# First unit of the feed-forward products: three sums ahead of the next operands, GpSimd held there; first norm: a buffer for every square, the second part's squares added by GpSimd

## The diff under test

**In the units.** A helper `product_sum` does what `summed` did. In unit 0 of each layer the sums for i = 1, 2 and 3 leave the loop: those for i = 1 and 2 now stand between `operand_lo(0, 5)` and `operand_lo(0, 6)`, that for i = 3 behind `operand_lo(0, 6)`, all ahead of `operand_lo(1, 0)`. GpSimd, before the weight sums of unit 1, waits for `operand_lo(0, 5)` and no longer for `operand_lo(0, 3)`.

**In the first norm.** Every square has its own buffer (`first_squares`), so `square` waits for no sum. VectorE adds the squares of part 0 and GpSimd those of part 1, behind the root of part 0. The table copies move from the head of VectorE's list to places behind `mean_square(0, 0)` and `diagonal(0, 0)`. ScalarE's chunk 0 comes ahead of part 1's squares, four of which move behind the high parts of part 0; chunks 1, 2, 3 follow k = 1, 3, 5 where it was 1, 5, 7. The idle products go from 7 and 8 to 2 and 4. TensorE's `norm_sum(0, 1)` moves behind chunk 2, `norm_spread(0, 1)` behind chunk 3, and on VectorE `mean_square(0, 1)` comes ahead of the last low part of part 0.

```diff
+        first_squares = home("first_squares", [P, KD, NTOK], F32, "act")
...
 # tensor
                 if L == 0:
-                    unread_products(7)
+                    unread_products(2)
                     norm_sum(0, 0)
-                    unread_products(8)
+                    unread_products(4)
                     norm_spread(0, 0)
                     unread_products(4)
...
-                        if (p, k) == (0, 0):
+                        if (p, k) == (0, 0 if L else 2):
                             norm_sum(0, 1)
-                        if (p, k) == (0, 2):
+                        if (p, k) == (0, 2 if L else 3):
                             norm_spread(0, 1)
 # scalar
                     if first:
                         act.wait_ge(x0_in[4 * p + k // 2].sem, 16)
-                    elif q:
+                        act.activation(first_squares[:, k, PARTS[p]], x_sb[:, k, PARTS[p]], ACT.Square, scale=D ** -0.5).then_inc(squared.sem, 1)
+                        return
+                    if q:
...
                     for k in range(KD):
                         square(0, k, 0)
+                    first_part(0)
                     for k in range(4):
-                        square(0, k, 1)
-                    first_part(0)
-                    for k in range(4, KD):
                         square(0, k, 1)
                     for k in range(KD):
                         norm_hi(0, 0, k)
-                        if k in (1, 5, 7):
-                            first_part({1: 1, 5: 2, 7: 3}[k])
+                        if k < 4:
+                            square(0, 4 + k, 1)
+                        if k in (1, 3, 5):
+                            first_part((k + 1) // 2)
 # gpsimd
-                    sum_squares(0, 0, [(k, 0) for k in range(1, KD - 1)])
                     root(0, 0, 0)
+                    for k in range(1, KD - 1):
+                        total = square_sum[:, PARTS[1]]
+                        pool.wait_ge(squared.sem, square_at(True, k, 1) + 1)
+                        pool.drain()
+                        pool.tensor_tensor(total, first_squares[:, 0, PARTS[1]] if k == 1 else total, first_squares[:, k, PARTS[1]], ALU.add).then_inc(square_summed.sem, 1)
                     root(0, 0, 1)
...
-                    pool.wait_ge(lo_made.sem, lo_made.at(L, made_by(s - 1, 3)))
+                    pool.wait_ge(lo_made.sem, lo_made.at(L, made_by(s - 1, 3 if s > 1 else 5)))
 # vector
-            dve.wait_ge(tab_done.sem, DH)
-            for h in (0, 2, 1, 3):
-                dve.tensor_copy(bvec[:, h, 0:SEQ], ps[:, h, :])
-            dve.tensor_copy(bvec[:, :, SEQ:NTOK], ps[:, 4, :].rearrange("p (h n) -> p h n", h=DH)).then_inc(tab_late.sem, 1)
...
                 if L == 0:
+                    for k in range(1, KD - 1):
+                        sum_first(k)
                     mean_square(0, 0)
-                    sum_first(1)
+                    table_out(0)
+                    table_out(2)
                     diagonal(0, 0)
-                    sum_first(2)
+                    table_out(1)
+                    table_out(3)
+                    dve.tensor_copy(bvec[:, :, SEQ:NTOK], ps[:, 4, :].rearrange("p (h n) -> p h n", h=DH)).then_inc(tab_late.sem, 1)
+                    scaled(0, 0, 0)
                     first_low(0)
-                    for k in (3, 4, 5):
-                        sum_first(k)
-                    scaled(0, 0, 0)
-                    sum_first(6)
                     for k in range(KD):
                         if k + 1 < KD:
                             scaled(0, 0, k + 1)
                         rest(0, 0, k)
-                        if k in (1, 5, 7):
-                            first_low({1: 1, 5: 2, 7: 3}[k])
-                mean_square(0, 1)
-                diagonal(0, 1)
+                        if k in (1, 3, 5):
+                            first_low((k + 1) // 2)
+                        if k == 6:
+                            mean_square(0, 1)
+                    diagonal(0, 1)
...
                 operand_lo(0, 5)
+                dve.wait_ge(first_out.sem, first_out.at(L, 1))
+                product_sum(0, 1, part[0][:, :], sg[:, 0, second])
+                dve.drain()
+                product_sum(0, 2, part[1][:, :], part[0][:, :])
+                dve.drain()
                 operand_lo(0, 6)
+                product_sum(0, 3, part[1][:, :], part[1][:, :])
...
-                        if i == 1:
+                        if i == 1 and s:
...
-                        if i == 2 and kind == "in":
+                        if i == 2 and kind == "in" and s:
...
-                        if i == 3 and kind == "in":
+                        if i == 3 and kind == "in" and s:
```

More of the change, by code:

```diff
@@ L994, in norm_sum @@
                     pe.wait_ge(squared.sem, squared.at(L, 2 * KD * q + square_at(first, KD - 1, p) + 1))
-                    if first and p:
+                    if first and not p:
                         pe.wait_ge(first_summed.sem, KD - 2)
@@ L998, in norm_sum @@
                         pe.wait_ge(square_summed.sem, square_summed.at(L, 2 * (KD - 2) * q + summed_at(first, KD - 2, p) + 1))
+                    last_squares = first_squares[:, KD - 1, :] if first else squares[:, 1, :]
                     for n, t in enumerate(PART_TILES[p]):
-                        for k, rows in enumerate((square_sum[:, t * P:(t + 1) * P], squares[:, 1, t * P:(t + 1) * P])):
+                        for k, rows in enumerate((square_sum[:, t * P:(t + 1) * P], last_squares[:, t * P:(t + 1) * P])):
                             mm = pe.matmul(ps[:, norm_banks(q, L, p)[0], 2 * n:2 * n + 2], rows, cst("ones", 0, 2), start=k == 0, stop=k == 1)
@@ L1656, in square @@
                     if k >= 2:
-                        if first and p:
-                            act.wait_ge(first_summed.sem, max(1, k - 2))
-                        else:
-                            act.wait_ge(square_summed.sem, square_summed.at(layer, 2 * (KD - 2) * q + summed_at(first, max(1, k - 2), p) + 1))
+                        act.wait_ge(square_summed.sem, square_summed.at(layer, 2 * (KD - 2) * q + summed_at(first, max(1, k - 2), p) + 1))
                     act.activation(squares[:, k % 2, PARTS[p]], x_sb[:, k, PARTS[p]], ACT.Square, scale=D ** -0.5).then_inc(squared.sem, 1)
@@ L2319, in sum_first, with table_out @@
                 def sum_first(k):
-                    a = square_sum[:, PARTS[1]]
-                    dve.wait_ge(squared.sem, square_at(True, k, 1) + 1)
+                    a = square_sum[:, PARTS[0]]
+                    dve.wait_ge(squared.sem, square_at(True, k, 0) + 1)
                     dve.drain()
-                    dve.tensor_tensor(a, squares[:, 0, PARTS[1]] if k == 1 else a, squares[:, k % 2, PARTS[1]], ALU.add).then_inc(first_summed.sem, 1)
+                    dve.tensor_tensor(a, first_squares[:, 0, PARTS[0]] if k == 1 else a, first_squares[:, k, PARTS[0]], ALU.add).then_inc(first_summed.sem, 1)
+                def table_out(h):
+                    dve.wait_ge(tab_done.sem, DH)
+                    dve.tensor_copy(bvec[:, h, 0:SEQ], ps[:, h, :])
                 if L == 0:
+                    for k in range(1, KD - 1):
+                        sum_first(k)
                     mean_square(0, 0)
-                    sum_first(1)
+                    table_out(0)
+                    table_out(2)
                     diagonal(0, 0)
-                    sum_first(2)
+                    table_out(1)
+                    table_out(3)
+                    dve.tensor_copy(bvec[:, :, SEQ:NTOK], ps[:, 4, :].rearrange("p (h n) -> p h n", h=DH)).then_inc(tab_late.sem, 1)
+                    scaled(0, 0, 0)
                     first_low(0)
-                    for k in (3, 4, 5):
-                        sum_first(k)
-                    scaled(0, 0, 0)
-                    sum_first(6)
                     for k in range(KD):
@@ L2339, in _ @@
                         rest(0, 0, k)
-                        if k in (1, 5, 7):
-                            first_low({1: 1, 5: 2, 7: 3}[k])
-                mean_square(0, 1)
-                diagonal(0, 1)
+                        if k in (1, 3, 5):
[3 more added lines that the diff above has]
+                    diagonal(0, 1)
+                else:
+                    mean_square(0, 1)
+                    diagonal(0, 1)
                 scaled(0, 1, 0)
@@ L2757, in t_lo, with product_sum @@
                     dve.tensor_tensor(th_lo[:, slot, :, :], src, th_hi[:, slot, :, :].bitcast(F32), ALU.subtract).then_inc(th_split.sem, 1)
+                def product_sum(s, i, dst, a):
+                    dve.wait_ge(w_used.sem, w_used.at(L, used_by(s, i)))
+                    return dve.tensor_tensor(dst, a, ps[:, product_bank(s, i), 0:HALF], ALU.add).then_inc(part_made.sem, 1)
                 def operand_lo(s, i):
@@ L2830, in summed @@
                     def summed(dst, a, i):
```

(3 more changed lines are left out.)

## The program it belongs to

```python
h = rms(x, norm_mix)
x = x + (gates * branches(h)) @ w_o
h2 = rms(x, norm_ffn)
gt, up = split(h2 @ w_ffn_in, 2)      # 1024 x 5632
x = x + (silu(gt) * up) @ w_ffn_out   # 2816 x 1024
```

## The kernel as it stood

| what | value |
|---|---|
| median of three runs | 2117.38 us (2116.64 to 2120.63) |
| profiled execution, its own time | 2117.41 us |
| its span from first to last instruction | 2115.6 us |
| TensorE busy (matmul) | 2073.4 us, 98% |
| VectorE busy | 1536.2 us, 73% |
| ScalarE busy | 1161.2 us, 55% |
| GpSimd busy | 529.4 us, 25% |
| chain that ended last | TensorE 78%, VectorE 11%, ScalarE 4% |

### Its profile

How to read it: one execution, slowest core, us unless ns; L and a number is a source line. 1 busy time by engine, 2 the same in 40 slices (tenths; PEclk the granted TensorE clock), 3 DMA queues, 4 the chain that set the end, 5 groups by cost and what they waited for, 6 DMA issues and landing times.

```text
span 2115.6 us, 40337 instructions
## 1 busy us (share of the span) xinstructions
PE 2073.4 (98%) x14418; PEld 1936.3 (92%) x14418; DVE 1536.2 (73%) x3307; ACT 1161.2 (55%) x2565; POOL 529.4 (25%) x415
## 2 busy tenths in 40 slices
PE   8999999999999999999999999999999999999999
PEld 7998868888998999999999987788889989999999
DVE  5467877646848989898645678766477599898984
ACT  4236776566434666566432467665663356566652
POOL 1120030200021554445211200203000234544450
PEclk9999999999999999999999999999999999999999
DMA  5224224233330232222322331341424312222232
GB/s 195 92 85 139 90 79 134 78 94 131 124 120 31 78 103 71 90 76 92 109 99 83 116 117 68 102 139 60 148 78 130 110 44 77 91 75 95 71 105 76
DMA packets 95605, 205.97 MB, mean 97 GB/s; under 512 B 21232, under 2 KB 50544, under 8 KB 95088
## 3 DMA queue, kind: packets, MB, share of 16 engines
q1 hardware_dynamic: 95408, 203.40, 29.5%
HBM read 179.41 MB, written 23.95 MB: 96 GB/s over the span
## 4 chain that ended last, share of the span: by engine, by line
PE 78%; DVE 11%; ACT 4%; DVEq 3%; issue 2%; POOL 1%; DMA 0%; SPq 0%; ACTq 0%
PE ps L1092 15%; PE ps L1018 9%; PE ps L1579 9%; PE ps L1581 9%; PE ps L1580 9%; PE ps L1038 7%; PE ps L1104 5%; DVE op_lo L2764 3%; PE ps L1269 2%; PE ps L1289 2%; PE ps L1165 2%; PE ps L1210 1%; DVEq L2239 1%; PE ps L1383 1%; DVEq L2845 1%
## 5 line engine op out<-in xcount | busy, mean ns | idle before, releaser
L2246 DVE TENSOR_TENSOR w_lo<-raw,w_hi 128x1024 fp32r<-128x1024 f32 (+4 forms) x128 | 146.0, 1141 | 168.3 <-ACT w_hi L1625 163.8
L1092 PE MATMUL ps<-h_hi,w_hi 128*128 128x320 f32 x768 | 246.0, 320 | 0.0
L1092 PE MATMUL ps<-h_hi,w_lo 128*128 128x320 f32 x768 | 237.3, 309 | 0.0
L1092 PE MATMUL ps<-h_lo,w_hi 128*128 128x320 f32 x768 | 237.2, 309 | 0.0
L1625 ACT ACTIVATE w_hi<-raw 128x1024 fp32r<-128x1024 f32 (+4 forms) x128 | 125.8, 983 | 197.2 <-PE ps L1018 115.1
L2199 POOL TENSOR_TENSOR rsq<-ssq,mhalf 128x12 f32<-128x12 f32 (+3 forms) x56 | 117.0, 2090 | 418.8 <-DVE ssq L2358 359.2
L1579 PE MATMUL ps<-th_hi,op_hi 128*128 128x320 f32 x640 | 202.2, 316 | 15.0 <-DVE part L2832 15.0
L2764 DVE TENSOR_TENSOR op_lo<-w_sums,op_hi 128x512 fp32r<-128x512 f32 (+1 forms) x256 | 186.8, 730 | 17.0 <-ACT op_hi L1625 2.6
L1581 PE MATMUL ps<-th_hi,op_lo 128*128 128x320 f32 x640 | 199.1, 311 | 0.0
L1580 PE MATMUL ps<-th_lo,op_hi 128*128 128x320 f32 x640 | 199.0, 311 | 0.0
L1625 ACT ACTIVATE op_hi<-w_sums 128x512 fp32r<-128x512 f32 (+1 forms) x256 | 147.6, 588 | 89.1 <-PE ps L1581 75.7
(11 more groups left out here) (415 smaller groups left out, 6211.2 us busy)
## 6 DMA issues: line engine op xcount, KB each, us to landing
raw<-in_weights SPq DMA_DIRECT2D x176, 512.0 KB, 3.5
raw<-in_weights SPq DMA_DIRECT2D x72, 384.0 KB, 3.0
gates<-gst SPq DMA_DIRECT2D x72, 160.0 KB, 1.8
g<-gates SPq DMA_DIRECT2D x12, 960.0 KB, 6.8
ktb<-in_cache_fox_kt SPq DMA_DIRECT2D x16, 384.0 KB, 4.7
vc<-in_cache_fox_v SPq DMA_DIRECT2D x16, 384.0 KB, 3.7
out_y_t<-x_sb SPq DMA_DIRECT2D x12, 320.0 KB, 2.2
raw<-in_weights SPq DMA_DIRECT2D x8, 416.0 KB, 3.1
```

The source lines that it names most:

```text
L1092: mm = pe.matmul(ps[:, 5, 0:HALF], w[:, kk * P:(kk + 1) * P], h_pair[x][:, kk, half * HALF:(half + 1) * HALF], start=kk == 0 and n == 0, s ...
L2246: return dve.tensor_tensor(low[:, 0:width], raw[raw_slot(c)][:, 0:width], high[:, 0:width].bitcast(F32), ALU.subtract)
```

## Timing with the edit

The edit hardly moved the run time (+0.22%).

| | kernel before | changed kernel |
|---|---|---|
| median, runs beside each other | 2116.24 us (2114.78 to 2120.63, 9 runs) | 2121.58 us (2120.41 to 2123.95, 9 runs) |
| profiled execution, its span | 2117.41, 2115.6 us | 2121.74, 2120.0 us |

The ratio is 1.0022, with a 95% interval of 1.0011 to 1.0032: 4.7 us slower by the ratio and 5.3 by the medians, just over the 0.2% bound. The forecast was 2119.4 us; 2121.58 lies 0.02 us inside the upper end of the range, on the side to which I gave a chance of 0.12. The forecast was 2.0 us above the kernel before, so the change costs over twice what it said. That the time is in the range at all is in part luck: the median of the kernel before came out 1.1 us lower beside it (2116.24) than the 2117.4 from which I had added up. The two profiled executions differ by 4.33 us. I read where in the same order as before.

The account below looks back on a forecast made before the run. TensorE, busy nearly throughout, was taken to wait chiefly behind VectorE's `part` sums (15.0 us) and low parts of h (4.6 us). 2117.41 + 2.2 (start) - 0.2 (units) = 2119.4 us, range 2115.2 to 2121.6.

Parts of the forecast that it names:

- The hole of the units moves and does not go: Units: TensorE's 4.22 us wait ahead of (0,5) becomes 5.8 ahead of (1,3), clock low behind; 0.1 us saved per layer.
- The lead of 0.6 us from the hold: Units: with GpSimd's weight sums started later, VectorE reaches low part (1,3) 0.6 us earlier, bounds zero to 1.6.
- The start up to the first product: First norm: first product at 21.0 us against 23.03, 2.0 us ahead.
- The turns: VectorE and GpSimd waiting for each other's whole SBUF instructions; first product 2.0 us ahead, 3.6 without them.
- TensorE's list from there to part 1: Start: first product to part 1's first takes 15.8 us, formerly 13.07; part 1 starts at 36.85, 0.75 later.
- The clock behind it: Start: low clock behind the new 2.9 us hole ahead of part 1 costs 1.5 us, between 0 and 1.5.
- clock stays low longer: Rival, units: all 24 matmuls of (1,3) and (1,4) run slow, 1.4 us more per layer, 2122.2 us; chance 0.12.
- The estimate without turns: Start without GpSimd delaying VectorE: +1.15 us, whole 2118.4; chance 0.27 shared with the clock staying up.

Follow-up runs that it names:

- sums ahead of the pair work: Kernel before with the units' edits alone, and unit 0's sums for i = 5 and 6 also put ahead of VectorE's pair work: 2121.0 us, ratio 1.0016.
- the start alone: Kernel before with only the change's first-norm edits, units as before: 2121.22 us, ratio 1.0023.
- placement put back: Changed kernel with `norm_sum(0, 1)` behind chunk 0 and `norm_spread(0, 1)` behind chunk 2 again: 2118.73 us, ratio 1.0002 to the kernel before.
- two variants of the units: Kernel before with the units' edits, plus sums 5 and 6 ahead of the pair work (2121.0 us) or 16 idle products ahead of (1,3) (2116.88 us).

## Looking back

### Why the prediction came out as it did

Its steps, in its own order:

- *The hole of the units moves and does not go.* Right in the profiled execution: no wait ahead of (0,5), 5.82 us ahead of (1,3) (forecast 5.8), a low clock behind it, 0.1 us a layer. As a price of the edit it is too good: over ten layers the stretch is 0.35 us longer than before, not 0.1 shorter. That VectorE's list is the bound fits the sums ahead of the pair work (3.4 + 3.2 us).
- *The lead of 0.6 us from the hold.* Low part (1,3) starts 9.58 us behind (0,4) where it was 9.96: 0.4 ahead. The sign is right, the cause is not: the sums' early place makes the lead, and the hold takes 0.45 us of it.
- *The start up to the first product.* Forecast 21.0, measured 21.71. `mean_square` is done at 13.53 for 12.95: squares 2 to 7 wait for x (they start at 8.35), and VectorE's sums end at 11.36, where I had 10.6. Other executions of this start have it at 12.04 to 13.45 (the start alone 12.97, first product 21.16), so this is the execution's more than a wrong step. The diagonal is delayed as forecast (ends 15.8 for 15.2). The turns cost 2.0 us for 1.6.
- *TensorE's list from there to part 1.* This step failed: 15.8 us forecast (its terms add up to 15.75), 18.16 measured. The wait ahead of part 1 was right (2.94 for 2.9), and `norm_sum` with the wait behind it slightly under (1.9 for 2.1). The three chunks took 9.02 us for 7.7, chunk 3 and spread 4.30 for 3.05. Both excesses are slow matmuls. The same list took 15.59 us in the start alone, in its fastest execution, so 15.8 was its price with few slow matmuls and not the usual one.
- *The clock behind it.* 1.5 us forecast, 1.55 measured.

In sum the start was to cost 2.2 us and cost 5.3 in the profiled execution: 0.7 by the first product, 1.3 and 1.25 by spells that were longer than the one of before or that I had not counted, less 0.2. The term that was mis-sized is that of the low clock. I had taken one new spell, ahead of part 1, and kept the old one at its length in the kernel before. I treated a low-clock spell as a fixed price of a given hole. Behind 2.9 to 3.0 us of idling ahead of the first product the profiles show 8 slow matmuls (kernel before), 16 (changed), 7 (start alone), 20 (sums ahead of the pair work, old start) and 27 (placement put back), the last two on through `norm_sum`: the length goes by execution. What the new start adds for certain is a second hole of 2.94 us, and in all three profiles that have it some 11 matmuls behind it are slow. The rival "clock stays low longer" had the right resource and nearly the right time (2122.2). In the profile of the changed kernel it is in the wrong place, as it put the loss in the units; its spell of over 20 slow matmuls in the units does occur, in one layer each of two other profiles, where the stretch takes 52.6 us for 51.2: the 1.4 us that it named.

The Trainium skill (SBUF — State Buffer, section "SBUF: two separate sides") has the pair of ports of VectorE and GpSimd as a lock held for a whole instruction. The trace agrees with it: the diagonal took 1.18 us beside a sum of GpSimd's and 0.42 without. The estimate without turns (2118.4) was further off than the one with them.

What stays open is what sets the length of a slow spell in one execution, and how the loss of 4.7 us divides between the turns, the place of the spread and the spells. That no spell stands at the start where idle products fill its holes is shown, in four profiles; that the groups of executions are told apart by spells alone is argued from one profile of the upper group and none of the lower.

### What to carry to other kernels

When TensorE's list is reordered, ask of each short dependent chain (sum, root, diagonal, spread, scale, low part) which products lie beneath it, and keep a product there; here, moving the spread behind the last chunk made the wait 2.1 us longer at once, more than the 1.3 us by which the start had been shortened. Price a hole as its length plus a slow spell of uncertain length, and keep the range open on that side, since a shorter path with a new hole can lose by it. Where a hole can't be closed, a few products that nobody reads, ended before the operand arrives, were worth 4.3 us in the changed kernel, and nothing in the kernel before; and when one engine's list is the bound, moving work within it moves the hole.

### What the runs showed of the hardware

- The profile's granted clock can read 1.00 where the matmuls come at the low pace. In the changed kernel:

```profile
21.71:27.10 5.39, 5.38 (x17) 5.39 (x18) 5.09 (x11) 3.13 (x7) 1.56 (x1) 1.00 0.11 25
```

  These are 17 matmuls of 384 columns in 5.39 us, 0.32 apiece, the pace of 1.2 GHz, at a column of 1.00. The starts of the matmuls told more than the column.
- A spell of low clock behind one hole of 2 to 3 us lasted from 2.5 to 12 us: 8 matmuls from 23.5 us in the kernel before, and from 20.8 to 32.7 us with the placement put back, with TensorE never idle in it. The three that lasted beyond 8 us (placement put back, and two variants of the units) all run on through `norm_sum`, whose 12 passes took 2.35 us in them and 1.25 at full pace.
- One kernel's executions can lie in groups 5 us apart (2113.8 to 2115.3 and 2118.7 to 2120.0) with nothing changed; where idle products stand in the holes of the start and of the units (2111.5 to 2112.9) they do not. With the holes of the start alone filled they still spread (2115.6 to 2119.8).
- VectorE's sums that read PSUM took 0.48 us beside GpSimd's weight sums and alone; only its operations with two operands in SBUF were stretched (2.59 for 1.49, 1.78 for 0.69).
